# Layer 1's last step with the tokens as rows: gate, residual sum and final norm in the layout of the PSUM bank

### Which function is being tuned?

```python
for l in range(2):
    sh1, sc1, g1, sh2, sc2, g2 = split(silu(c) @ ada_w[l] + ada_b[l], 6)
    h = rmsnorm(x, norm1_g[l]) * (1 + sc1) + sh1
    ...                                           # conv branch, pooling branch, their gates -> y
    x = x + g1 * (y @ w_out[l] + b_out[l])
    h = rmsnorm(x, norm2_g[l]) * (1 + sc2) + sh2
    x = x + g2 * peer(h)                          # 8 heads x 16 experts of 16384 for each token
return x * rsqrt(mean(x * x, over channels) + 1e-6) * final_g
```

### What was edited?

Layer 1 no longer turns the sum of the experts back. VectorE gates it where it lies, adds x and norms in the same layout; the output is stored in that layout and put in order on the host. For this x, the gate and the final gain are needed with the tokens as rows too:

- x: eight matmuls against the identity, behind `Q0`'s projection, write it to bank 5; ScalarE copies it to `x_rows` (over constants of layer 0 that nothing reads any more).
- gate and gain: the bias of the gate and the gain come as a small input `in_rows` (4 x 512 numbers), loaded behind the last weight chunk. In the last step of `G2` two matmuls with `lanes` spread them over the 32 partitions of each band: the bias is added onto the gate, the gain goes beside it. VectorE's copy behind token 10 is 512 wide instead of 256, and the turn and the take fall away in layer 1.
- mean: `mean_w` is rewritten once as `token_mean`, a matrix of 1/1024 where two partitions hold the same token, so that one matmul of one column sums the four bands.

```diff
+        x_rows, lanes, token_mean = vecs[:, 0:256], vecs[0:4, 256:384], mean_w[:, :]
...
-                ADA_COPY[l][i + 1] = ADA_TURN[l][i + 2] = ADA_TAKE[l][i + 3] = b
+                ADA_COPY[l][i + 1] = b
+                if l == 0:
+                    ADA_TURN[l][i + 2] = ADA_TAKE[l][i + 3] = b
...
+            sp.wait_ge(ln_ready, DEPTH)
+            sp.dma_start(rows_in, rows_dram[:, :]).then_inc(rows_given, 16)
             sp.wait_ge(fin_ready, 1)
-            sp.dma_start(out[:, :, :], fin).then_inc(out_done, 16)
+            sp.dma_start(out[:, :], fin).then_inc(out_done, 16)
...
+                    if l == DEPTH - 1 and g == Q1:
+                        act.wait_ge(x_rows_mm, 1)
+                        act.activation(x_rows, ps[:, X_ROWS_BANK, 0:256], ACT.Copy)
                     copy_group(l, g)
...
-                copy_group(l, PEER_SUM)
+                if l < DEPTH - 1:
+                    copy_group(l, PEER_SUM)
             preload(ACT.Sqrt)
-            act.wait_ge(x_ready, DEPTH)
-            rms_root(DEPTH * 3 + 1, DEPTH * 4 + 1, WIN - OWN)
+            act.wait_ge(mean_mm, DEPTH * 4 + 1)
+            act.activation(root[:, 0:1], ps[:, MEAN_BANK, 0:1], ACT.Sqrt, bias=eps[:, 0:1]).then_inc(root_ready, 1)
...
                 take_gate(1)
+                if l == DEPTH - 1:
+                    dve.wait_ge(mean_mm, DEPTH * 4)
+                    dve.tensor_copy(lanes.rearrange("p (q t) -> p q t", q=4), ident[0:4, 0:4].unsqueeze(2).broadcast_to([4, 4, 32]))
+                    dve.tensor_scalar(token_mean.rearrange("p (q t) -> p q t", q=4),
+                                      ident4[:, :].unsqueeze(1).broadcast_to([P, 4, 32]), 1.0 / D, None,
+                                      ALU.mult).then_inc(token_mean_ready, 1)
...
+            gate_rows, gain_rows = ada_rows[:, 0:256], ada_rows[:, 256:512]
+            y_rows, y_squares = product[:, 0, 0:256], product[:, 0, 256:512]
+            dve.wait_ge(v_mm, sum(TOKENS))
+            dve.tensor_tensor(y_rows, ps[:, V_BANK, 0:256], gate_rows, ALU.mult)
+            dve.drain()
+            dve.tensor_tensor(y_rows, y_rows, x_rows, ALU.add)
+            dve.drain()
+            dve.scalar_tensor_tensor(y_squares, y_rows, 1.0, y_rows, ALU.mult, ALU.mult,
+                                     accum_out=squares[:, 0:1]).then_inc(squares_ready, 1)
             dve.wait_ge(root_ready, DEPTH * 3 + 1)
-            dve.reciprocal(rs[:, 0:OWN], root[:, 0:OWN])
+            dve.reciprocal(rs[:, 0:1], root[:, 0:1])
             dve.drain()
-            dve.tensor_tensor(fin, fin, over_groups(rs[:, 0:OWN], OWN), ALU.mult).then_inc(fin_ready, 1)
+            dve.scalar_tensor_tensor(fin, y_rows, rs[:, 0:1], gain_rows, ALU.mult, ALU.mult).then_inc(fin_ready, 1)
...
+                if chunk == STREAM[-1]:
+
+                    pe.wait_ge(rows_given, 16)
+                    pe.wait_ge(token_mean_ready, 1)
+                    for r in range(2):
+                        last = pe.matmul(ps[:, ADA_BANK, r * 256:(r + 1) * 256], lanes,
+                                         rows_in[:, r * 256:(r + 1) * 256], start=(r == 1), stop=True)
                 last.then_inc(w_mm, 1)
...
+                if l == DEPTH - 1:
+
+                    pe.wait_ge(x_sum, DEPTH)
+                    for j in range(KD):
+                        q, i = divmod(j, 2)
+                        last = pe.matmul(ps[q * 32:(q + 1) * 32, X_ROWS_BANK, i * P:(i + 1) * P],
+                                         x_t[:, j, WIN - OWN:], ident[:, :], start=True, stop=True)
+                    last.then_inc(x_rows_mm, 1)
...
-                turn(l, PEER_SUM)
                 if l == 0:
+                    turn(l, PEER_SUM)
                     ada_step(TAIL[5])
-            mean_of(DEPTH * 4 + 1, OWN)
+            pe.wait_ge(squares_ready, 1)
+            pe.matmul(ps[:, MEAN_BANK, 0:1], token_mean, squares[:, 0:1], start=True,
+                      stop=True).then_inc(mean_mm, 1)
```

More of the change, by code:

```diff
@@ L91, with build @@
 NVEC = V_FG + KD
-def build(nc, x, vectors, mask_in, inv_in, weights, experts, out):
+def build(nc, x, vectors, mask_in, inv_in, rows_dram, weights, experts, out):
     ctx = ExitStack()
@@ L156, in build @@
         rows_sb = sb("rows_sb", [P, 2, D])
+        rows_in = product[0:4, 1, 512:1024]
+        squares = sb("squares", [P, 1])
+        x_rows, lanes, token_mean = vecs[:, 0:256], vecs[0:4, 256:384], mean_w[:, :]
         red = sb("red", [P, WIN])
@@ L234, in build @@
         fin_ready = sem("fin_ready")
+        rows_given = sem("rows_given")
+        token_mean_ready = sem("token_mean_ready")
+        x_rows_mm = sem("x_rows_mm")
+        squares_ready = sem("squares_ready")
         out_done = sem("out_done")
@@ L827, in _ @@
                         take_mod(ADA_TAKE[l][i])
[L829 to L842, removed]
+                if l < DEPTH - 1:
+                    dve.wait_ge(group_turned, number(l, PEER_SUM) + 1)
+                    by_gate = product[:, 1, 0:KD * s].rearrange("p (k t) -> p k t", k=KD)
+                    gate2 = mod[:, l, G2 * KD:(G2 + 1) * KD].rearrange("p (q j) -> p q j", q=tiles_of(l, PEER_SUM))
+                    dve.tensor_tensor(by_part(l, PEER_SUM, by_gate), all_turned(l, PEER_SUM),
+                                      gate2.unsqueeze(3).broadcast_to([P, *gate2.shape[1:], s]),
+                                      ALU.mult).then_inc(group_read, 1)
+                    dve.drain()
+                    dve.tensor_tensor(x_t[:, :, o0:], x_t[:, :, o0:], by_gate, ALU.add)
+                    dve.drain().then_inc(x_ready, 1)
@@ L870, in ada_step @@
                         last = pe.matmul(ps[q * 32:(q + 1) * 32, ADA_BANK, u * 256:(u + 1) * 256], c_act[:, k, :],
-                                         ring[:, chunk_slot(chunk), w:w + 256], start=(k == 0), stop=(k == KD - 1))
+                                         ring[:, chunk_slot(chunk), w:w + 256], start=(k == 0),
+                                         stop=(k == KD - 1 and chunk != STREAM[-1]))
+                if chunk == STREAM[-1]:
[4 more added lines that the diff above has]
+                                         rows_in[:, r * 256:(r + 1) * 256], start=(r == 1), stop=True)
                 last.then_inc(w_mm, 1)
@@ L1122 @@
     x0 = np.asarray(x[0])
+    rows = np.concatenate([np.asarray(v).reshape(4, 256) for v in (ada_b[DEPTH - 1][G2 * D:], final_g)], axis=1)
     in_maps = []
@@ L1135 @@
                                                                (P, len(WINDOWS), 64))),
-            "in_weights": weights, **{f"in_experts{l}": experts[l] for l in range(DEPTH)}})
+            "in_rows": rows, "in_weights": weights, **{f"in_experts{l}": experts[l] for l in range(DEPTH)}})
     nc = bacc.Bacc("TRN2", target_bir_lowering=False, num_devices=1)
@@ L1139 @@
     res = run_bass_kernel_spmd(nc, in_maps, core_ids=list(range(CORES)))
-    tokens = [res.results[core]["out_x"].transpose(2, 1, 0).reshape(OWN, D) for core in range(CORES)]
+    tokens = [res.results[core]["out_x"].reshape(4, OWN, 256).transpose(1, 0, 2).reshape(OWN, D)
+              for core in range(CORES)]
     return np.concatenate(tokens, axis=0)[None]
```

11 lines of the change are left out of this document (6 added, 5 removed).

### What did one profiled run look like?

The page is one execution under the profiler, slowest core; times in us unless marked ns, Lnnn a source line. Parts: engine busy times, 40 slices in busy tenths (PEclk is TensorE's granted clock), DMA queues, the critical chain, the costliest instruction groups (busy, mean ns, idle before and its releaser), DMA issues.

```text
span 703.9 us, 6962 instructions; the slowest of 8 cores (699.4 to 703.9 us)
## 1 busy us (share of the span) xinstructions
PE 478.4 (68%) x2498; PEld 169.3 (24%) x2498; DVE 269.0 (38%) x584; ACT 132.9 (19%) x438; POOL 112.4 (16%) x147
## 2 busy tenths in 40 slices
PE   2679985765932656776676856777896663776774
PEld 1134321321421111221121211222333331332221
DVE  1025980213198222322223322422293228544343
ACT  3001132402011101111111111212216112212212
POOL 1000050000011211222122212210003003223320
PEclk9999998767765666677665866686887666665555
DMA  8999999999999999999999999995999999999993
GB/s 262 338 339 338 329 346 339 341 341 335 337 342 335 341 339 332 334 337 344 343 328 338 340 343 340 329 336 209 312 338 344 342 345 319 342 336 344 338 330 133
DMA packets 32289, 230.14 MB, mean 327 GB/s; under 512 B 3712, under 2 KB 3968, under 8 KB 4480
## 3 DMA queue, kind: packets, MB, share of 16 engines
q1 hardware_dynamic: 18576, 131.14, 54.9%
q0 software_dynamic: 13680, 98.57, 41.7%
HBM read 229.56 MB, written 0.13 MB: 326 GB/s over the span
## 4 chain that ended last, share of the span: by engine, by line
DMA 63%; PE 20%; DVE 7%; issue 3%; ACT 3%; SPq 2%; DVEq 1%; POOL 1%; ACTq 0%; POOLq 0%
DMA gather<-in_experts,idx 39%; DMA ring<-in_weights 22%; PE ps L901 12%; PE ps L1057 4%; DVE product L819 2%; DMA gather<-in_experts,idx_single 2%; PE ps L870 1%; SPq L340 1%; PE ps L916 1%; ACT wz L557 1%; PE ps L1039 1%; POOL gather L414 1%; ACT acts L550 1%; DVE red L604 0%; PE ps L989 0%
## 5 line engine op out<-in xcount | busy, mean ns | idle before, releaser
L819 DVE SCALAR_TENSOR_TENSOR product<-gather,ps 128x1024 f32<-128x1024 f32 x94 | 114.8, 1221 | 235.8 <-DMA gather<-in_experts,idx 223.0
L1057 PE MATMUL ps<-gather,wz 128*32 128x256 f32 (+1 forms) x504 | 128.1, 722 | 107.8 <-ACT wz L557 107.5
L901 PE MATMUL ps<-ring,gather 128*32 128x256 f32 (+2 forms) x768 | 156.3, 592 | 24.9 <-DMA ring<-in_weights 13.7
L414 POOL DMA_INDIRECT gather<-in_experts,idx x93 | 87.3, 939 | 396.4 <-PE ps L1057 253.4
L1039 PE MATMUL ps<-h_rows,sel 128*128 128x512 f32 x188 | 93.2, 590 | 0.0
L870 PE MATMUL ps<-ring,c_act 128*32 128x256 f32 x768 | 74.2, 527 | 15.7 <-DMA ring<-in_weights 15.6
L901 PEld LDWEIGHTS ps<-ring,gather 128*32 128x32 f32 (+2 forms) x768 | 54.4, 149 | 114.8 <-issue 86.2
L550 ACT ACTIVATE acts<-dots 128x1 f32<-128x1 f32 x94 | 19.1, 203 | 291.6 <-DVE product L819 291.6
L1057 PEld LDWEIGHTS ps<-gather,wz 128*32 128x32 f32 (+1 forms) x504 | 21.4, 151 | 161.1 <-ACT wz L557 158.0
L1039 PEld LDWEIGHTS ps<-h_rows,sel 128*128 128x128 f32 x188 | 39.5, 261 | 83.9 <-issue 63.9
L473 ACT ACTIVATE rows_sb<-ps 128x512 f32<-128x512 f32 (+2 forms) x22 | 12.7, 578 | 174.7 <-PE ps L901 169.0
(11 more groups left out here) (125 smaller groups left out, 217.7 us busy)
## 6 DMA issues: line engine op xcount, KB each, us to landing
ring<-in_weights SPq DMA_DIRECT2D x124, 1024.0 KB, 32.7
gather<-in_experts,idx POOLq DMA_INDIRECT x93, 17.6
vecs<-in_vectors SPq DMA_DIRECT2D x1, 400.0 KB, 3.5
x_t<-in_x SPq DMA_DIRECT2D x1, 376.0 KB, 3.8
inv<-in_inv SPq DMA_DIRECT2D x1, 128.0 KB, 5.0
out_x<-gather SPq DMA_DIRECT2D x1, 128.0 KB, 1.9
mask<-in_mask SPq DMA_DIRECT2D x1, 47.0 KB, 4.1
gather<-in_experts,idx_single POOLq DMA_INDIRECT x2, 14.9
```

The source lines that it names most:

```text
L414: pool.indirect_dma_start(gather[:, n % GBUF, :], None, experts[l][:, :], bass.IndirectOffsetOnAxis(ap=idx[:, half, pair:pair + 1], axis=0 ...
L819: dve.scalar_tensor_tensor(product[:, 0, :].rearrange("p (b n) -> p b n", b=2), gather[:, n % GBUF, 0:D].rearrange("p (b n) -> p b n", b=2 ...
L901: last = pe.matmul(ps[part * count:(part + 1) * count, bank, 0:width], src[:, k, at_:at_ + count], ring[:, slot, w:w + width], start=(k == 0),
L1057: last = pe.matmul(ps[q * s:(q + 1) * s, V_BANK, 0:width], wz[:, n % NWZ, 63 - col:63 - col + s], gather[:, n % GBUF, D + q * width:D + (q ...
```

### What were the times without the change?

| what | us |
| --- | --- |
| median of 3 runs | 704.14 (702.74 to 704.43) |
| profiled execution, its own time | 705.92 |
| span of its slowest core (core 6) | 703.9 |
| spans of the other cores | 699.4 to 703.4 |
| core 6: start of L473 to issue of the output (L342) | 5.15 (696.49 to 701.64) |
| core 4, the one with the shortest span: the same stretch | 5.16 (692.11 to 697.27) |
| core 0: the same stretch | 5.15 (696.11 to 701.26) |

### Did it help?

About level: a run takes 0.27% less time than it did.

The changed kernel took 702.28 us in the median of 20 runs (700.52 to 704.84), the kernel before 704.18 us in 20 runs beside it (702.12 to 705.86). The ratio is 0.9973 with a 95% interval of 0.9964 to 0.9983: 1.9 us less, between 1.2 and 2.5. The forecast was 702.0.

What follows compares the result with a forecast made beforehand. Full DMA engines bound the kernel until the last gather lands, then one serial chain of 5.15 us; its new steps sum to 3.04, so 704.14 - 2.1 = 702.0 us, with an 8-in-10 range of 700.9 to 703.5.

Steps and rivals of the forecast that it cites:

- Gate and add: First two VectorE steps of the end, gating and adding x: 0.52 us each, start to start with the drain.
- Square with a sum: VectorE squaring with accumulation after x is added: 0.46 us, scaled from a longer dot product; bounds 0.42 and 1.26.
- Mean matmul: Fourth step of the end, TensorE's one-column matmul for the mean: 0.62 us, bounds 0.50 and 0.67.
- Root: Root of one column in the end, after the mean: 0.23 us, from a 128x1 Gelu's 0.20 plus a 0.03 gap.
- Reciprocal: Reciprocal of one column in the end, after the root: 0.24 us, from 0.16 plus the drain's 0.08.
- Last product: Final VectorE pass of 256 columns, up to the output's issue: 0.45 us, from 0.43 plus 0.02.
- What is hidden: Work put ahead of the end costs nothing, covered by waits of TensorE and VectorE and by gathers in flight.
- The detour coming through: Rival, token loop: TensorE's extra work behind token 9 delays gathers, up to 1.5 us passing through, 703.5; chance 0.08.
- The chain was dearer: Rival, end: square, narrow root and reciprocal cost their upper bounds, so the gain is 1.0 us, 703.1; chance 0.07.
- the cores' last gathers land 2 us later: Rival, last landing: cores better in step land gathers 2 us later, so the gain goes unseen, 704.1; chance 0.06.
- The slower one: Rival, behind token 9: TensorE waits for the 8 KB load; landing at 655 would give 712; chance 0.04.
- the faster one: Case that the whole kernel gains more than 0.3% of 704.14, ending below 702.03 us; chance 0.44.

Runs made afterwards that it cites:

- the additions: Kernel before plus only the work put ahead of the end, old end kept and nothing reading it: 704.77 us, ratio to before 0.9991.
- the repeated one: The changed kernel run once more, unaltered, on another chip against the kernel before: 702.06 us, ratio 0.9957.
- The two shorter ends: Changed kernel with the gain multiplied during the wait for the mean: 702.43 us, 0.9961; that plus the mean matmul in one pass: 702.18 us, 0.9959.
- the same sixteen matmuls: Changed kernel with sixteen spreading matmuls behind token 9 instead of two: 708.83 us, ratio to before 1.0047.

### Why was the prediction right, and which of its terms were off, point by point?

- **What bounds it.** Right for the end and for the token loop. The end is one chain on every core (5.22 us on all eight before, 3.24 after), and time put into it shows in full (5.5 for 5.0, with about 1.5 of uncertainty). In the loop the DMA engines are the bound as long as the gathers come no more than about 11 us apart. The cover was put too high: 15 us of work in flight were forecast, and the queue ran dry 13 to 14 us after the last issue.
- **Gate and add.** Forecast 0.52 each, measured 0.50 each. **Square with a sum:** 0.46 forecast, 0.48 measured (694.70 to 695.18): scaling the long dot product by its columns was the right one of the two ends. One of the reasons given for it does not hold: not all passes of 256 columns in the rows take 0.42, since the reduction L604 takes 0.61. That the square would go by the price of a product and not by that of a reduction was a guess that came out.
- **Mean matmul.** 0.62 forecast, 0.63 measured (695.18 to 695.81), against 0.67 with 32 columns. The Trainium skill ("VectorE: DVE Perf Modes", section "The TRN2 errata") would have 1 and 32 columns cost the same, and step 4 at 0.67; the trace shows 0.04 less, and both weight loads of 0.50 as before.
- **Root.** This term was mis-sized: 0.23 forecast, 0.29 measured (695.81 to 696.10). I took the 0.20 of a Gelu; the root of one column takes 0.26, and it differs from the Gelu by a bias from memory and by reading PSUM. The root's own price with 32 columns, 0.29, was the nearer row.
- **Reciprocal.** 0.24 forecast, 0.25 measured. **Last product:** mis-sized too, 0.45 forecast, 0.51 measured (696.35 to 696.86). I took the 0.43 of a product of two tiles; with the factor per partition from memory it is 0.48, and the issue came 0.03 behind.
- **The sum.** 3.04 forecast, 3.16 measured, so 1.99 instead of 2.11 saved in this stretch, and 702.28 instead of 702.0. That the median agrees so closely is in part luck, since the runs place the gain only between 1.2 and 2.5 us.
- **What is hidden.** Right in each place: alone, the additions gave 0.9991 (0.9976 to 1.0006). The matmuls of x took 0.66, below the 1.1 allowed. The two spreading matmuls took 1.12 to 2.07 by core; against the 0.43 of the turns that is 0.7 to 1.6, slightly above the 0.6 to 1.5 forecast, at no cost that the runs show. VectorE's two writes took 0.35 from the start of the first to the end of the second, out of a wait of 1.09.
- **The rivals.** The detour coming through needs gathers some 11 us or more apart, and they were at most 6.4. The chain was dearer by 0.12, not by 1.1. That the cores' last gathers land 2 us later did not happen: in each of the seven traces with the new end the last expert matmul ended no later than 696.5, against 696.4 before. The slower one needed a load that lands late; it was issued 69 us before its use (560.0 and 628.6), and even issued at the moment of use it took at most 7.1 us, which the gathers in flight cover.
- **The chances.** The ratio, 0.9973, lies within 0.3% of before, the case that was given 0.51; the bound itself, 0.9970, is inside the interval, so the runs do not decide between this case and the faster one (0.44).

What stays open: the run times gave 1.9 us for the changed kernel in the first comparison and 3.0 us in the repeated one, where the end gives 2.0 in both. The intervals cover this, and no experiment separates a further gain of up to 1 us from the spread between runs. The two shorter ends, at 2.7 and 2.9 us below the kernel before, do not settle it, since they were set against the same runs of that kernel.

### What carries over to other kernels?

Where the DMA engines are full until the last transfer lands, as in this kernel's token loop, what counts is the chain behind that landing, and each microsecond taken from it counts. Elsewhere in this kernel the DMA engines are not full (a share of 0.61 from 480 to 490 in the changed kernel), and no run here tells what counts there. The end was shortened here by leaving out steps that change engine or layout: the copy, the turn and the squaring on another engine. Work put ahead of such an end is free as long as the detour on the engine that frees the buffers stays shorter than what is in flight. What is in flight can be estimated, as buffers times the time of one transfer, but the estimate was too high here (15 us, where 13 to 14 were found and dips began at a distance of 11.5), so leave a margin. Judge an effect of this size by a stretch that is the same on all cores (here to 0.01 us), not by the span, which moved by 2.8 us, most of it for reasons that did not repeat.

### What did the runs show of the hardware that I had not expected?

- On VectorE an operand per partition from memory cost about 0.06 us: 0.48 against 0.42 for a fused pass of 128x256 (L875 and L870 above). On ScalarE it cost about 0.09: 0.296 in the mean for the two columns of `wz` (L572), which have a scale from memory, against 0.203 for the one-column activations L459 and, in the earlier trace rows, L550, which have none. All of these read SBUF. The root with its bias took only 0.26. It reads PSUM, and the 256 columns of the earlier trace rows took 0.38 from PSUM (L473) against 0.42 from SBUF (L438), so the two together would give the 0.26; no run separates them.
- Multiplying 128x256 by one factor per partition took 0.35 us, less than a product of two tiles (0.42), though it has such an operand. The Trainium skill ("VectorE: DVE Perf Modes", section "The perf-mode tier table") gives `tensor_scalar` on fp32 in SBUF twice the rate of `tensor_tensor`. An estimate from it, with the 0.96 GHz that the same page of the Trainium skill gives VectorE in the section "The TRN2 errata": 128 of the 256 cycles, 0.13 us, off the 0.42, and 0.06 for the operand, is 0.35, and the trace agrees.
- A load of 8 KB took 5.3 to 7.1 us by core to its use amid full gathers, where the 376 KB of `x_t` at the start of the program landed in 4.1 us.
- The granted clock sets a detour's length: the same sixteen matmuls took 14.0 us on two cores, at 0.50 on both, and 10.7 on core 1, at 0.66 in the mean. Time multiplied by clock is 7.0 and 7.1.
